# Attention pairs laid out by half products, and what follows them, in a hybrid decoder step

### What does this kernel compute?

```python
h, gate = ada_norm(x, c, ada_w, ada_b, norm_g)
qa, ka, va, ga, qb, kb, vb, gb, lr = split_cols(h @ w_in, EVEN_SPLITS)
qa = rms_norm(qa.reshape(b, length, H_A, HD_A), qn_g)
la = log_sigmoid(lr @ w_lr + b_lr) / GLA_TAU        # low-rank forget gates
oa = swa_prompt(...) or swa_sample(...)             # window 128, 16 heads of 64, sinks, bias
ob = rms_norm(gated linear attention(qb, kb, vb, la), gla_g)
mixed = concatenate([oa * silu(ga), ob * silu(gb)])
return x + gate * (mixed @ w_out)
```

### What was edited?

The low-rank product moves from before the pairs (number 2) to behind them (number 18, N_LR). Attention of a pair is spread over the next products: the second head's scores, the first head's transposes and outputs go between the quarters of the next query product, the second head's transposes and outputs and the next pair's norm and scores between those of the gate product. The low-rank product and the first two GLA products take up what follows pair 7, the sample attention and the low-rank gates. The keys' transposes go inside the first query product. ScalarE and VectorE are reordered to match (`exponentials`, `gate_silu`, `maxima`, `probabilities` are the old loops' bodies as functions). The first GLA head's queries are evacuated to QS, at a place of its own, and 32 copies of sample outputs become four. In the output product the inner order is new, the state updates go behind the first row block's evacuation, the weight split of the second block (`split_hi`, `split_lo` of N_W0 + 1) into the splitting of the mixed tiles, and GpSimd loads the first two residuals once the last sample outputs are done, ahead of waiting for the states. The wait for the state store is moved to behind the output product. The diff, cut to its core:

```diff
 N_KV = 0
-N_A = 3
-N_B = N_A + 2 * 8
+N_A = 2
+N_LR = N_A + 2 * 8
+N_B = N_LR + 1
...
+        OSm, QS = u(8128, 8, NS), u(7584, T)
...
-            load(2, 0, wie[:, :, C_LR:C_LR + RANK], RANK)
...
                 load(i * 2 + (N_A + 1), (N_A + 1) % 2, wie[:, :, ds(i * 128 + C_GA, 128)])
+            load(N_LR, N_LR % 2, wie[:, :, C_LR:C_LR + RANK], RANK)
...
-            with pool.Fori(0, HB) as h:
+            def gla_states(h, beside=None):
...
                 pool.dma_start(ST, I["state_gla"][0][:, ds(h, 1)].rearrange("b h p e -> p (b h) e")).then_inc(s["b_sld"], 16)
+                if beside is not None:
+                    beside()
                 wait_for(s["b_sup"], h * 8 + 8)
                 pool.dma_start(O[8][0][:, ds(h, 1)].rearrange("b h p e -> p (b h) e"), ST).then_inc(s["b_stf"], 16)
-                wait_for(s["b_stf"], h * 16 + 16, "b_free")
+                if beside is None:
+                    wait_for(s["b_stf"], h * 16 + 16, "b_free")
+
+            with pool.Fori(0, HB - 1) as h:
+                gla_states(h)
+
+            def first_residuals():
+                pool.wait_ge(s["b_so"], HB)
+                pool.wait_ge(s["res_st"], 16)
+                pool.wait_ge(s["res_st2"], 16)
+                for j in range(2):
+                    pool.dma_start(resb[:, j], res_d[0][j:j + 1].rearrange("k p t -> p (k t)")).then_inc(rld[j], 16)
+
+            gla_states(HB - 1, first_residuals)
             def reload(w, q):
...
-                load(0, 1)
+                if w > 0:
+                    load(0, 0)
+                    load(0, 1)
...
             out_product(0, res_d[0], res_d[1])
+            pool.wait_ge(s["b_stf"], 16 * HB)
...
+            def exponentials(i, e):
+                act.wait_ge(s["a_mxd"], i * 2 + (e + 1))
+                for b in range(4):
+                    A(S[:, b], S[:, b], ACT.Exp, bias=nm[:, b:b + 1], accum_out=den[:, b:b + 1]).then_inc(s["a_exp"], 1)
+                A(es, nm, ACT.Exp, bias=sk2[:, e:e + 1]).then_inc(s["a_exp"], 1)
...
-                split_hi(n + 1, 0)
...
-                if not first:
-                    probs_copied(i - 1, 1)
+                if first:
+                    act.wait_ge(s["kct_ps"], 2)
+                    A(KCT, X[:, 0:2, :].rearrange("p a (b c) -> p (a b) c", c=128), ACT.Copy).then_inc(s["kct_sb"], 1)
+                else:
+                    probs_copied(i - 1, 0)
+                    exponentials(i - 1, 1)
+                    gate_silu(i - 1)
                 evac(n, 1, QT[:, HALF:T])
                 act.wait_ge(s["ev"], n * 2 + 2)
...
-                split_hi(n + 2, 1)
...
+                else:
+                    probs_copied(i - 1, 1)
                 act.wait_ge(s["a_ms"], i * 1 + 1)
...
-                    if e == 0:
-                        evac(n + 1, 1, gate[:, HALF:T])
-                        probs_copied(i, 0)
-                wait_for(s["ev"], n * 2 + 4)
-                A(gate, gate, ACT.Silu).then_inc(s["a_eg"], 1)
...
+                evac(n + 1, 1, gate[:, HALF:T])
+                exponentials(i, 0)
...
+            split_hi(N_B, N_B % 2)
+            act.wait_ge(s["half"], 2 * N_LR + 1)
+            A(LR[0:RANK, 0:HALF], PJ[0:RANK, 0, 0:HALF], ACT.Copy).then_inc(s["ev"], 1)
+            probs_copied(7, 0)
+            exponentials(7, 1)
+            gate_silu(7)
+            act.wait_ge(s["half"], 2 * N_LR + 2)
+            A(LR[0:RANK, HALF:T], PJ[0:RANK, 1, 0:HALF], ACT.Copy).then_inc(s["ev"], 1)
+            split_hi(N_B + 1, (N_B + 1) % 2)
+            ada_rows(25)
             probs_copied(7, 1)
...
+            for c in range(2):
+                evac(N_B, c, QS[:, c * HALF:(c + 1) * HALF])
...
+                    A(OSm[64 * e:64 * e + 64, 4 * kv:4 * kv + 4, :].rearrange("p g (b t) -> p b g t", t=NQ),
+                      X[64 * kv:64 * kv + 64, 4, 0:32 * NB].rearrange("p (b g u t) -> p b g u t", b=NB, u=2, t=NQ)[:, :, :, e],
+                      ACT.Copy).then_inc(s["s_act"], 1)
...
-                split_lo(n + 1, 0)
+                if not first:
+                    probabilities(i - 1, 0)
+                split_lo(n + 1, 1)
...
+                else:
+                    probs_copied(i - 1, 0)
+                    maxima(i - 1, 1)
+                ada_sum(i * 1 + 17, mod[0][:, ds(i * 2 + 32, 2), :], ds(i * 2 + 32, 2))
+                if not first:
+                    probabilities(i - 1, 1)
+                split_lo(n + 2, 0)
                 if not first:
                     probs_copied(i - 1, 1)
-                ada_sum(i * 1 + 17, mod[0][:, ds(i * 2 + 32, 2), :], ds(i * 2 + 32, 2))
+                dve.wait_ge(s["a_rb"], i * 2 + 2)
+                STT(QN, QT, qg8, E, ALU.mult, ALU.mult).then_inc(s["a_qn"], 1)
                 if not first:
                     gated(i - 1)
...
-                split_lo(n + 2, 1)
                 dve.wait_ge(s["bias_ld"], i * 16 + 16)
...
+                maxima(i, 0)
...
+            probabilities(7, 0)
+            split_lo(N_B, N_B % 2)
+            probs_copied(7, 0)
+            maxima(7, 1)
+            probabilities(7, 1)
             probs_copied(7, 1)
-            gated(7)
-
             dve.wait_ge(s["rel_st"], 16 * 18)
...
-                    if w == 0 and k == 6:
+                    if w == 0 and k == 0:
+                        link(V.memset(wsum, 0.0))
+                    if w == 0 and k == 5:
+                        gla_squares(HB - 1)
                         gla_masks(HB - 1, 1)
                     if w == 0 and k == 8:
                         gla_masks(HB - 1, 2)
-                        gla_squares(HB - 1)
                     if w == 0 and k == 10:
                         gla_masks(HB - 1, 3)
-                    if w == 0 and k >= KT - 2:
-                        gla_gate(HB - 1, k - (KT - 2))
+                    if w == 0 and k == 11:
+                        gla_gate(HB - 1, 0)
+                        gla_gate(HB - 1, 1)
+                    if w == 0 and k == 13:
+                        split_lo(N_W0 + 1, (N_W0 + 1) % 2)
...
-                if w == 0:
-                    for g in range(4):
-                        gla_state_updates(HB - 1, g)
-                    link(V.memset(wsum, 0.0))
...
-                        if not (last and j == 1):
+                        if not (last and j == 1) and not (w == 0 and first and j == 0):
...
+                        if w == 0 and first and j == 0:
+                            for g in range(4):
+                                gla_state_updates(HB - 1, g)
...
+            for i in range(9):
                 n = i * 2 + N_A
-                nothing = lambda: None
-                if before is None:
-                    product_and_ada(n, 1, i * 1 + 16, i * 16 + 144)
+                if i == 0:
+                    beside = [nothing, keys_transposed, nothing, nothing]
                 else:
-                    product_and_ada(n, 1, i * 1 + 16, i * 16 + 144,
-                                    between=[nothing, lambda: probs_transposed(i - 1, 1),
-                                             lambda: head_outputs(i - 1, 1, before), nothing])
-                product_half(n + 1, 0, 0, between=[lambda: query_norm(i), nothing])
-                pe.wait_ge(s["a_qn"], i * 1 + 1)
-                scores(i, 0, kv)
-                product_half(n + 1, 0, 1)
-                probs_transposed(i, 0)
-                pe.wait_ge(s["a_mxd"], i * 2 + 1)
-                scores(i, 1, kv)
-                head_outputs(i, 0, kv)
-
-            for kv in range(2):
-                pair_of_heads(4 * kv, kv, 0 if kv else None)
-                for i in range(4 * kv + 1, 4 * kv + 4):
-                    pair_of_heads(i, kv, kv)
-            probs_transposed(7, 1)
-            head_outputs(7, 1, 1)
-            pe.wait_ge(s["a_gate"], 9)
-
-            pe.wait_ge(s["a_qs"], 16)
-            for p in range(4):
-                for e in range(2):
+                    beside = [lambda: scores(i - 1, 1, (i - 1) // 4), lambda: probs_transposed(i - 1, 0),
+                              lambda: head_outputs(i - 1, 0, (i - 1) // 4), nothing]
+                if i == 8:
+                    product(n, 0, between=beside)
+                    break
+                product_and_ada(n, 0, i + 16, i * 16 + 144, between=beside)
+                product(n + 1, 1, between=[both(nothing if i == 0 else lambda: probs_transposed(i - 1, 1), lambda: query_norm(i)),
+                                           nothing if i == 0 else lambda: head_outputs(i - 1, 1, (i - 1) // 4),
...
                 def product_ada(j, between=()):
                     product_and_ada(n + j, (N_B + j) % 2, h * 6 + (24 + j), h * 96 + (272 + 16 * j), between)
                 if h == 0:
...
+                    product_ada(0, between=[both(lambda: probs_transposed(7, 1), sample_scores), lambda: head_outputs(7, 1, 1),
+                                            nothing, sample_probs_transposed])
                 else:
...
```

(13 more changed lines are left out.)

254 lines of the change are left out of this document (133 added, 121 removed).

### Where does the old version spend its time?

One profiled execution on the slowest core, in us unless ns is written; L12 is line 12 of the kernel. 1 busy time (PEld: TensorE's weight loads), 2 busy tenths in 40 slices (PEclk: granted clock), 3 DMA queues, 4 the chain that ended last, 5 costly groups with the idle time before them and its releaser, 6 DMA issues.

```text
span 3095.6 us, 53060 instructions
## 1 busy us (share of the span) xinstructions
PE 2923.6 (94%) x22444; PEld 2710.0 (88%) x22444; DVE 1092.6 (35%) x1560; ACT 882.6 (29%) x1289; POOL 238.7 (8%) x381
## 2 busy tenths in 40 slices
PE   5699997999997997999999999999999999899998
PEld 3588886999996996989899898989989898799998
DVE  4334442232233335334233343423334342432422
ACT  3144443233232123222222222222222222311321
POOL 1020000000000000001010100101010010110111
PEclk7799997999998997999999999999999999999999
DMA  9963331666663443344353534425353442565442
GB/s 322 309 186 116 116 113 36 195 199 187 196 191 98 131 134 99 92 133 143 90 169 89 174 97 134 143 89 168 90 174 97 128 144 88 195 194 149 122 129 64
DMA packets 525812, 442.85 MB, mean 143 GB/s; under 512 B 12255, under 2 KB 492021, under 8 KB 525056
## 3 DMA queue, kind: packets, MB, share of 16 engines
q1 hardware_dynamic: 485664, 300.30, 33.7%
q0 software_dynamic: 39808, 139.43, 12.8%
q10 hardware_dynamic: 144, 0.07, 0.0%
HBM read 370.36 MB, written 72.51 MB: 143 GB/s over the span
## 4 chain that ended last, share of the span: by engine, by line
PE 88%; DMA 4%; DVE 3%; ACT 3%; issue 1%; POOL 0%; ACTq 0%; DVEq 0%; SPq 0%; POOLq 0%
PE PJ L1489 70%; DMA W_raw<-in_ada_w_even 3%; PE X L1945 2%; PE X L1471 2%; PE AD L1506 2%; PE X L1939 2%; PE X L1912 1%; PE X L1896 1%; PE X L1887 1%; PE X L1506 1%; PE X L1722 1%; ACT W_hi L592 1%; PE X L1630 1%; DMA work<-in_x_prompt 0%; PE AD L1514 0%
## 5 line engine op out<-in xcount | busy, mean ns | idle before, releaser
L1489 PE MATMUL PJ<-act_hi,W_hi 128*128 128x272 f32 x5888 | 1727.3, 293 | 42.1 <-DVE act_lo L1073 15.4
L1489 PE MATMUL PJ<-act_lo,W_hi 128*128 128x272 f32 x5888 | 1704.7, 290 | 0.0
L1489 PE MATMUL PJ<-act_hi,W_lo 128*128 128x272 f32 x5888 | 1703.7, 289 | 0.0
L1489 PEld LDWEIGHTS PJ<-act_hi,W_hi 128*128 128x128 f32 x5888 | 1117.8, 190 | 87.5 <-issue 67.3
L1489 PEld LDWEIGHTS PJ<-act_lo,W_hi 128*128 128x128 f32 x5888 | 1118.3, 190 | 2.9
L1489 PEld LDWEIGHTS PJ<-act_hi,W_lo 128*128 128x128 f32 x5888 | 1115.9, 190 | 0.0
L978 DVE TENSOR_TENSOR W_lo<-W_raw,W_hi 128x2048 fp32r<-128x2048 f32 x185 | 423.9, 2291 | 629.0 <-ACT W_hi L592 622.8
L592 ACT ACTIVATE W_hi<-W_raw 128x2048 fp32r<-128x2048 f32 x185 | 352.8, 1908 | 274.5 <-PE PJ L1489 255.0
L596 ACT ACTIVATE tiles<-PJ 128x272 f32<-128x272 f32 (+1 forms) x224 | 89.1, 398 | 1004.2 <-PE PJ L1489 1003.5
L1389 DVE SCALAR_TENSOR_TENSOR W_raw<-W_raw,work,X 128x512 f32<-128x512 f32 x128 | 90.0, 744 | 143.7 <-PE X L1896 143.7
L1506 PE MATMUL AD<-W_raw,cs 128*32 128x256 f32 x1280 | 85.5, 412 | 14.7 <-DMA W_raw<-in_ada_w_even 13.5
(11 more groups left out here) (343 smaller groups left out, 2108.9 us busy)
## 6 DMA issues: line engine op xcount, KB each, us to landing
W_raw<-in_w_in_odd SPq DMA_DIRECT2D x96, 1024.0 KB, 5.8
W_raw<-in_ada_w_even SPq DMA_DIRECT2D x24, 2048.0 KB, 9.7
W_raw<-in_ada_w_odd SPq DMA_DIRECT2D x24, 2048.0 KB, 8.4
W_raw<-in_w_in_even SPq DMA_DIRECT2D x40, 1024.0 KB, 11.0
W_raw<-in_state_ret POOLq DMA_DIRECT2D x64, 512.0 KB, 6.7
out<-W_raw POOLq DMA_DIRECT2D x64, 512.0 KB, 3.2
W_raw<-in_w_out_odd SPq DMA_DIRECT2D x32, 1024.0 KB, 5.9
W_raw<-in_w_out_even SPq DMA_DIRECT2D x16, 1024.0 KB, 5.9
```

The lines of the kernel that those rows point to most:

```text
L1489: last = mm(PJ[:, c, 0:HALF], w[:, par, k], x[:, k, c * HALF:(c + 1) * HALF], start=(k == 0 and a == 0), stop=(k == KT - 1 and a == 2))
```

### What were the times without the change?

| what | value |
|---|---|
| runs | 3104.45, 3090.06, 3108.73 us, median 3104.45 |
| profiled execution | 3097.18 us, its span 3095.6 us |
| mean granted clock of TensorE | 0.962 |
| TensorE, VectorE, ScalarE, GpSimd busy | 94%, 35%, 29%, 8% |

### Did it help?

Faster: a run takes 1.5% less time than it did.

The changed kernel takes 3049.15 us, the median of 3048.14, 3054.64, 3047.64 and 3050.16; the kernel before takes 3103.49 beside it. The ratio is 0.985, 95% interval 0.9831 to 0.9868: faster by 1.5%, 41 to 52 us, where 64 were forecast from the profile and 3036 as the time. The profiled execution has a span of 3046.3 us, 49.3 less than before; two further profiles, taken later of both kernels, have 3044.8 and 3092.0 (47.2 less).

The account below looks back on a forecast made before the run. TensorE is mostly busy, so only its idle or half-clock places yield time. Pairs 15.8 and 1.5, tail 30.0, start 2.4, output product 13.7, second product 0.8: 64.2 us off 3097.2 gives 3033.0 (3040.3 from the median); forecast 3036, range 3014 to 3058.

Parts of the forecast that it names:

- Pairs: Attention's eight head pairs: all 15.8 us of waits vanish (bounds 0 to 19), plus 1.5 for slow product halves (0 to 3).
- The layout by halves: One head pair timed: 36.5 to 36.9 us per pair, about 2 us spare for second head and norm.
- the other pairs' gain: Each head pair, the first included, was to lose its two waits, 15.8 / 8 = 2.0 us.
- Tail: Behind the last pair: 43.5 us without a product become 13.5, a gain of 30.0 us, bounds 24 to 31.
- at full clock they cost half of what they take now: Behind the last pair: sample outputs take 5.6 us instead of 11.3, ada rows 1.9 instead of 3.4.
- a clock of 1.0 from 490 to 540: Behind the last pair: a stated sign that the forecast is right; a slice of 0.5 clock there would show it wrong.
- Start: Ahead of pair 0: with the low-rank product moved, its product starts at 164.2; gain 2.4 us, bounds -2 and 5.
- 3 us more as a possibility: At the start: the low-rank tile's 64-byte rows leaving could bring some 3 us, 67 instead of 64 in the sum.
- Output product: First output product: 12.2 us from the residual wait plus 1.5 from the inner order, 13.7 together, bounds 9 and 17.
- The inner order: First output product: sample outputs after the second tile, gates and split earlier; last matmul 1.5 us earlier.
- the first rival: Output product: alternation of state product, mask and low half leaves only 4 of 13.7 us; time 3046, chance 0.12.
- the rivals: Whole kernel: output-product lockstep 3046 (0.12), new wait per pair 3053 (0.10), better about 3022 (0.12), slower 3117 (0.04).

Follow-up runs that it names:

- e11: Changed kernel with five more squares of the queries on ScalarE in each of pairs 1 to 7, ahead of the real one; 3060.07 us, ratio 0.989.
- e3: Changed kernel with the last window keys staged for their store in an idle piece of the first GLA buffer, not the exponentials' buffer; 3044.1 us, ratio 0.9843.
- e10: Changed kernel with the edits of e1 and e3, and 56 of the 64 narrow matmuls of the sample outputs left out; one execution, 3020.14 us.
- e1: Changed kernel with VectorE making the first GLA head's modulation row sum ahead of the cumulated-decay chain instead of behind it; 3041.45 us, ratio 0.9821.
- e13: Changed kernel with the edits of e1 and e3 together, sample outputs in one run; 3030.59 us, ratio 0.9798.
- e2: Changed kernel with the 64 sample-output matmuls in two groups of 32, in the middle and at the end of a product half; 3045.87 us, ratio 0.985.
- e8: Changed kernel with the edits of e1 and e3, and the sample-output matmuls spread eight at a time behind every second product tile; 3035.46 us, ratio 0.9815.
- e5: Changed kernel with an unread copy of the low-rank tile's load (128 KB, 64-byte rows) issued at its old place; 3048.82 us, ratio 0.9863.
- e9: Changed kernel with the first output product's old inner order, its residual loads and late state updates kept; one execution, 3058.03 us.

### Why was the prediction right, and where it was not?

*Pairs: right, and somewhat too small.* The layout by halves holds: 36.6 us per pair, no wait, no 7.7 us half, and a spare near 2 us in the chain (e11). The gain over pairs 1 to 7 is 15.9 instead of 13.0. Before, TensorE stood still there for 12.7 us in the one profile and 14.1 in the other, and it never does in the changed kernel; the other 2.5 go with the clock, which was 0.99 there before and is 1.00 now. For the clock the prediction had counted 1.5 in eight pairs, and it had allowed 3.

*Pair 0: the step that failed was to give it the other pairs' gain.* The prediction laid out one pair and multiplied by eight. In the first one the exponentials' buffer holds the new window keys until GpSimd has stored them, and the square of the first queries needs this buffer. The change moved the keys' transposes into the first query product, half a product before the square, and the stores now land in 7 to 9 us instead of 2 to 3; the prediction priced the transposes alone ("a little"). The wait of 3.2 to 5.0 us, and the lower clock behind it, cost 5 to 8 us; with the buffer free (e3) the stage takes the 30.5 us of the forecast.

*Tail: two terms failed, the rest held.* By full-clock content the stretch comes to what was forecast: from e10, 36.2 less about 1.5 for its dip plus 6.4 is 41.1 from G2 to G4, and with 72.8 it makes 113.9 against 114.7. So terms that were too small and too large cancel in it. Two losses remain. First, the decay was moved one half later, and for the cover behind it the prediction looked at the exponentials, which are needed 14 us later. It left out what is queued in the same place on VectorE and needed at once: a sum of 0.17 us that TensorE waits for (e1, 5.7 us). Second, "at full clock they cost half of what they take now". They did not run at full clock: TensorE was busy without a gap, but the granted clock fell among the narrow matmuls. In the kernel before it had fallen earlier, in a stretch without work, and was low through them:

```profile
490.00:495.00 5.00, 0.01 (x1) 0.01 (x1) 2.50 (x5) 3.96 (x11) 0.00 (x0) 0.67 0.01 2
515.00:520.00 5.00, 5.00 (x30) 4.10 (x30) 0.00 (x0) 0.00 (x0) 0.00 (x0) 0.50 0.00 0
```

So I took the low clock for a consequence of the idle time; the old profile cannot tell what the narrow matmuls do without it. And at full clock a narrow matmul takes 0.115, at half 0.175 us, which is a factor of 1.5; 64 take 7.4, not 5.6. Together this is some 6 us: 4.0 to 5.5 for the clock (G2 to G4 of e13 and e1 against the 41.1) and 1.8 for the size. The sign of this in the prediction, a clock of 1.0 from 490 to 540, did not come: it is 0.50 in 495 to 505. Neither closing the gaps nor splitting nor spreading them (e2, e8) cures it, and no run shows what would.

*Start: right in size, for a reason that one profile could not carry.* 18.2 measured, 17.5 forecast (of which 2.4 is the term "Start", the rest comes back behind the pairs). But before's start moved by 7 us between two executions, so agreement within 1 us is luck.

The Trainium skill, "DMA: Bandwidth & Descriptors", section Specifications, asks for at least 512 B per transfer for line rate, and by it I had given 3 us more as a possibility. By that rule pair 0 of e5 should start later; its 160.0 neither bears this out nor excludes it.

*Output product: right in mechanism, the inner order mis-sized.* The residual wait went as forecast (12.3 of 12.7), and VectorE was not late with the second weights. The inner order brought 5.4 to 5.8 by e9, or 4.4 as what is left of 16.7 behind the residual wait, instead of 1.5. The second product got back 2.5, not 0.8. The lockstep that was the first rival is there (9.3 us in seven waits) but smaller than before (11.8): the sample outputs stand earlier, and the gates and the split no longer at the end.

*The sum.* Forecast 64.2 by profile; measured 49.3 and 47.2. On the columns the forecast comes to 63.2, and the mean of the two measured ones misses it by: pair 0 -6.7, tail -9.6, pairs +2.9, output product +3.0, start +0.7, GLA heads and everything behind O2 -5.2, where scatter is larger than any effect. Of the rivals none was the case; the losses lie in two single places that no rival named, and most of both can be had back: e13 is at 3030.6. That the time still lies within 3014 to 3058 is partly luck: the tail brought 20.4 us, outside its own bounds of 24 to 31, no bound covered the loss in pair 0, and the pairs and the output product made up for 6 of it. The stated 3018 to 3052 is not the sum of the terms' bounds either; these add up to 31.8 to 75.8 us, 3021 to 3065 from the profiled execution.

### What carries over to other kernels?

When work is laid out more densely, go through each engine's queue around the new order and ask what short instruction stands behind a long wait, and who waits for it; a sum of 0.17 us cost 5.7. When a step is moved by half a product, go through all that waited behind its old place. Lay out the first and the last pass of a loop by themselves, since they share buffers with what lies before them. And compare stages between marks, with a second profile of each kernel, before a difference of a few us is put down to the change.

### What was unexpected in the hardware?

A busy TensorE did not keep the granted clock up: in 495 to 500 us of the changed kernel it was busy 5.00 of 5.00 us at 0.50, among matmuls of 32 columns. (The profile models the ends of matmuls, so this says that no gap was seen, not that the engine was at its peak.) It also fell when these alternated with wide product tiles (0.50 in 495 to 500 of e8). Such a matmul lost less than the clock did: 0.175 us at the lower level (1.2 GHz), 0.115 at the upper (2.4).

The time from the second output product to the end, the same program in all kernels, took from 2085.6 to 2095.1 us. The loads at the start moved pair 0 by 7 us between two executions of the kernel before.
